# Turning the latent heads' probabilities by halves of the tokens, the first half between the third and fourth output products, the second half two heads to a bank

## The edit

The jobs of the eight latent heads' turns are cut otherwise. For the first half of the tokens, heads 16 to 19 go into one bank and heads 20 to 23 into another (`ta` 0 and 1, four transposes each). PE does these between wn2 with its sums and wn3, and ACT copies them in two instructions. For the second half, two heads share a bank (`tb` 4 to 7, four transposes each, one per output chunk), copied by ACT two heads at once. There are still 24 transposes in a layer; of ACT's copies there are six of 512 columns where there were eight of 384. In PE's order `tb` 4 and 5 stand ahead of `attend` 4, and `tb` 6 and 7 ahead of `attend` 5. The chunks get banks of their own: 6, 4, 5 and 6 instead of 6, 6, 6 and 4. On DVE `mix_low` 4 moves up behind `add_branch` 0, `mix_low` 5 behind `add_branch` 1, and `add_branch` 3 moves behind `mix_low` 7.

```diff
-            banks.plan([("mn", l), ("t", l, 16), ("t", l, 17)], mid3)
...
+            for b, n in ((6, ("mn", l)), (4, ("ta", l, 0)), (5, ("ta", l, 1)), (4, ("tb", l, 4)), (5, ("tb", l, 5)),
...
 # ACT
-                transposed(16)
-                transposed(17)
-                for c in range(4, 8):
-                    if c < 7:
-                        transposed(2 * c + 10)
-                        transposed(2 * c + 11)
+                for n in range(2):
+                    b = banks.take(act, ("ta", l, n))
+                    banks.give(act.activation(PTR[:, 4 * n:4 * n + 4, 0:P], two(b[:, :], P), ACT.Copy), ("ta", l, n))
+
+                def late_queries(c):
+                    copy(("tb", l, c), PTR[:, 2 * c - 8:2 * c - 6, P:384])
+
+                late_queries(4)
+                late_queries(5)
+                output(4, p2(l, "mla")[:, 0:1])
+                late_queries(6)
+                late_queries(7)
+                for c in range(5, 8):
                     output(c, p2(l, "mla")[:, c - 4:c - 3])
...
 # DVE
                 add_branch(0)
+                mix_low(4, p2(l, "mla")[:, 0:1])
                 add_branch(1)
-                mix_low(4, p2(l, "mla")[:, 0:1])
+                mix_low(5, p2(l, "mla")[:, 1:2])
                 add_branch(2)
-                mix_low(5, p2(l, "mla")[:, 1:2])
-                add_branch(3)
                 mix_low(6, p2(l, "mla")[:, 2:3])
                 mix_low(7, p2(l, "mla")[:, 3:4])
+                add_branch(3)
                 dve.wait_ge(m_sq, 8 * l + 8)
                 add_squares(dve, squares_out[1], 1, l_pre)
...
 # PE
                     if i == 2:
                         sums(("mn", l), (0,), added, ready=(l_pre, 6 * l + 3))
+                        pe.wait_ge(l_prob, 6 * l + 5)
+                        for n in range(2):
+                            bank = banks.open(pe, ("ta", l, n))
+                            for j in range(4):
+                                ins = pe.transpose(bank[:, j * P:(j + 1) * P], SA0[:, 8 + 4 * n + j, :], const("ident"))
+                            banks.close(ins, ("ta", l, n))
+
+                def turn_late_queries(c):
+                    bank = banks.open(pe, ("tb", l, c))
+                    for j in range(2):
+                        for half in range(2):
+                            a = (2 * j + half) * P
+                            ins = pe.transpose(bank[:, a:a + P], SA1[:, 2 * c + j, half * P:(half + 1) * P],
+                                               const("ident"))
+                    banks.close(ins, ("tb", l, c))
+
                 pe.wait_ge(l_prob, 6 * l + 6)
-                transposes(16)
-                transposes(17)
-                for c in range(4, 8):
-                    if c < 7:
-                        transposes(2 * c + 10)
-                        transposes(2 * c + 11)
+                turn_late_queries(4)
+                turn_late_queries(5)
+                attend(4, (16, 17))
+                turn_late_queries(6)
+                turn_late_queries(7)
+                for c in range(5, 8):
                     attend(c, (2 * c + 8, 2 * c + 9))
```

More of the change, by code:

```diff
@@ L1570, in build @@
             banks.turn = 0
-            banks.plan([("mn", l), ("t", l, 16), ("t", l, 17)], mid3)
-            for c in range(4, 8):
-                if c < 7:
-                    banks.plan([("t", l, 2 * c + 10), ("t", l, 2 * c + 11)], mid3)
-                banks.plan([("o", l, c)], mid3)
-            banks.plan([("mm", l)], mid3)
+            for b, n in ((6, ("mn", l)), (4, ("ta", l, 0)), (5, ("ta", l, 1)), (4, ("tb", l, 4)), (5, ("tb", l, 5)),
+                         (6, ("o", l, 4)), (4, ("tb", l, 6)), (5, ("tb", l, 7)), (4, ("o", l, 5)), (5, ("o", l, 6)),
+                         (6, ("o", l, 7)), (4, ("mm", l))):
+                banks.plan([n], (b,))
             for b in low4:
@@ L2241, in attend @@
                 def attend(c, heads):
-                    for hd in heads:
-                        banks.wait_drained(pe, ("t", l, hd))
                     if c < 4:
+                        for hd in heads:
+                            banks.wait_drained(pe, ("t", l, hd))
                         banks.wait_drained(pe, ("tc", l, c))
+                    else:
+                        banks.wait_drained(pe, ("ta", l, c // 2 - 2))
+                        banks.wait_drained(pe, ("tb", l, c))
                     bank = banks.open(pe, ("o", l, c))
@@ L2418, in layers_pe @@
                         sums(("mn", l), (0,), added, ready=(l_pre, 6 * l + 3))
-                pe.wait_ge(l_prob, 6 * l + 6)
-                transposes(16)
-                transposes(17)
-                for c in range(4, 8):
-                    if c < 7:
-                        transposes(2 * c + 10)
-                        transposes(2 * c + 11)
+                        pe.wait_ge(l_prob, 6 * l + 5)
[12 more added lines that the diff above has]
+                    banks.close(ins, ("tb", l, c))
+                pe.wait_ge(l_prob, 6 * l + 6)
+                turn_late_queries(4)
[4 more added lines that the diff above has]
+                for c in range(5, 8):
                     attend(c, (2 * c + 8, 2 * c + 9))
```

## The program it belongs to

```python
def _causal_attention(q, k, v):
    # q,k (B,S,H,dk), v (B,S,H,dv); blocks of 128 queries
    def block(c):
        s0 = c * ATTN_BLOCK
        qb = lax.dynamic_slice_in_dim(q, s0, ATTN_BLOCK, axis=1)
        s = jnp.einsum('bqhd,bkhd->bhqk', qb, k, preferred_element_type=jnp.float32) * scale
        mask = kpos[None, :] <= (s0 + jnp.arange(ATTN_BLOCK))[:, None]
        p = _masked_softmax(s, mask)
        return jnp.einsum('bhqk,bkhd->bqhd', p.astype(v.dtype), v)

def second_block(x, ...):
    for l in range(DEPTH_2):                      # 2 layers
        h = _rms_norm(x, attn_norm[l])
        ...                                       # projections, o_a = sparse heads
        o_b = _mla(c_q, c_kv, k_r, mla_q_norm[l], w_q_up[l], mla_kv_norm[l], w_kv_up[l], cos_b, sin_b)
        mixed = jnp.concatenate([_rms_norm(o_a, nsa_out_norm[l]), _rms_norm(o_b, mla_out_norm[l])], axis=-1)
        x = x + mixed @ w_out[l]
        h = _rms_norm(x, mlp_norm[l])
        x = x + jnp.square(jax.nn.relu(h @ w_ff1[l])) @ w_ff2[l]
    return _rms_norm(x, final_norm)
```

## Baseline

| | before |
|---|---|
| median of three runs | 1638.81 us (1633.34 to 1640.16) |
| the profiled execution's own time | 1639.89 us |
| its span | 1638.1 us |
| PE busy | 1592.5 us (97%) |
| DVE, ACT, POOL busy | 53%, 56%, 73% |
| mean granted TensorE clock | 0.996 |
| stretch of the change, layer 0 | 1116 to 1132 us of the span |
| stretch of the change, layer 1 | 1427 to 1443 us of the span |

### Profiler output for the unedited kernel

The page is one execution under the profiler, slowest core; times in us unless marked ns, Lnnn a source line. Parts: engine busy times, 40 slices in busy tenths (PEclk is TensorE's granted clock), DMA queues, the critical chain, the costliest instruction groups (busy, mean ns, idle before and its releaser), DMA issues.

```text
span 1638.1 us, 32070 instructions
## 1 busy us (share of the span) xinstructions
PE 1592.5 (97%) x12800; PEld 1462.3 (89%) x12800; DVE 873.3 (53%) x1817; ACT 917.7 (56%) x1552; POOL 1194.0 (73%) x500
## 2 busy tenths in 40 slices
PE   7999999999999999999999999999999999999998
PEld 7987899999999998888888888868999997799997
DVE  6798446992366667777611114878320078762101
ACT  7576565445444445555566666566664366666533
POOL 5664777988877787778788888315988870369885
PEclk9999999999999999999999999999999999999999
DMA  7443555665655555555666666522666663146663
GB/s 256 148 130 95 189 182 158 191 193 181 181 180 175 175 177 170 177 171 172 195 193 191 190 191 197 172 89 91 196 193 196 193 228 129 55 146 202 196 194 110
DMA packets 79891, 280.42 MB, mean 171 GB/s; under 512 B 8704, under 2 KB 9472, under 8 KB 79488
## 3 DMA queue, kind: packets, MB, share of 16 engines
q1 hardware_dynamic: 79744, 278.38, 54.0%
HBM read 277.30 MB, written 1.05 MB: 170 GB/s over the span
## 4 chain that ended last, share of the span: by engine, by line
PE 86%; DVE 7%; ACT 3%; POOL 2%; issue 2%; DMA 0%; DVEq 0%; SPq 0%; ACTq 0%; POOLq 0%
PE ps L2772 15%; PE ps L2128 13%; PE ps L2441 11%; PE ps L2750 7%; PE ps L2779 7%; PE ps L2751 7%; PE ps L2755 7%; PE ps L563 7%; POOL wl L213 1%; PE ps L2736 1%; PE ps L2738 1%; DVE small L1930 1%; PE ps L2262 1%; DVE attention L1926 1%; ACT attention L1729 1%
## 5 line engine op out<-in xcount | busy, mean ns | idle before, releaser
L2550 POOL TENSOR_TENSOR wl<-slots,wh 128x1024 fp32r<-128x1024 f32 x256 | 619.1, 2420 | 131.0 <-ACT wh L2488 128.4
L213 POOL TENSOR_TENSOR wl<-slots,wh 128x1024 fp32r<-128x1024 f32 x178 | 430.1, 2422 | 268.1 <-ACT wh L199 267.6
L2488 ACT ACTIVATE wh<-slots 128x1024 fp32r<-128x1024 f32 x256 | 271.9, 1062 | 356.8 <-issue 235.3
L199 ACT ACTIVATE wh<-slots 128x1024 fp32r<-128x1024 f32 x178 | 188.5, 1060 | 162.3 <-PE ps L2441 63.5
L2750 PE MATMUL ps<-xh,wh 128*128 128x256 f32 x1024 | 245.5, 281 | 0.0
L2751 PE MATMUL ps<-xl,wh 128*128 128x256 f32 x1024 | 242.4, 278 | 0.0
L2751 PEld LDWEIGHTS ps<-xl,wh 128*128 128x128 f32 x1024 | 193.0, 189 | 0.0
L2750 PEld LDWEIGHTS ps<-xh,wh 128*128 128x128 f32 x1024 | 192.9, 188 | 0.1
L213 POOL TENSOR_TENSOR third_lo<-slots,third_hi 128x1024 fp32r<-128x1024 f32 x58 | 141.1, 2433 | 28.5 <-ACT third_hi L199 28.3
L2772 PE MATMUL ps<-wh,xh 128*128 128x512 f32 x508 | 160.4, 397 | 0.0
L2772 PE MATMUL ps<-wh,xl 128*128 128x512 f32 x508 | 157.9, 392 | 0.0
(11 more groups left out here) (437 smaller groups left out, 3390.4 us busy)
## 6 DMA issues: line engine op xcount, KB each, us to landing
slots<-w SPq DMA_DIRECT2D x252, 512.0 KB, 3.6
slots<-wu SPq DMA_DIRECT2D x128, 512.0 KB, 3.5
slots<-wv SPq DMA_DIRECT2D x128, 512.0 KB, 3.5
arena<-bias SPq DMA_DIRECT2D x1, 2048.0 KB, 9.5
layer<-w SPq DMA_DIRECT2D x4, 512.0 KB, 4.6
attention<-w SPq DMA_DIRECT2D x4, 512.0 KB, 6.3
h<-xT SPq DMA_DIRECT2D x4, 256.0 KB, 6.7
arena<-keys SPq DMA_DIRECT2D x1, 1024.0 KB, 7.0
```

Of the source, the lines that this page charges most:

```text
L199: act.activation(self.hi[self.place[n]], self.slots[:, u % SLOTS, :], ACT.Copy).then_inc(self.rounded, 1)
L213: pool.tensor_tensor(self.lo[self.place[n]], self.slots[:, self.order[n] % SLOTS, :], self.hi[self.place[n]].bitcast(F32), ALU.subtract).t ...
L2488: act.activation(whv[:, r % 2, :], slots_v[:, r % SLOTS, :], ACT.Copy).then_inc(w_hi, 1)
L2550: pool.tensor_tensor(wlv[:, r % 2, :], slots_v[:, r % SLOTS, :], whv[:, r % 2, :].bitcast(F32), ALU.subtract).then_inc(w_lo, 1)
```

## Timing with the edit

About level: a run takes 0.28% more time than it did.

The changed kernel took 1638.95 us (median of 20 runs, 1634.80 to 1644.63), the kernel before 1635.26 us (median of 20, 1631.53 to 1643.56). The ratio is 1.0028 with a 95% interval of 1.0015 to 1.0041, so 2.5 to 6.7 us more. In a later session the same changed kernel came out at 1.0003 (0.9991 to 1.0015, 12 runs). The forecast was 1640.0 us, or 1.2 us more than before. The first session says that the change loses, and the second cannot tell it from no change. How much it loses needs more than the medians, since single executions of one kernel differ by 10 us and more. So the trace comes first.

The account below looks back on a forecast made before the run. PE bounds the kernel (86% of the span), but DVE's sum of squares releases `mm`. `mm` delays of 0.44 and 0.73 us make 1.2 us on 1638.81: 1640.0 us, range 1634 to 1644.5.

Parts of the forecast that it names:

- The formula: Layer 0: `mm` = 1120.48 + 6.92 + DVE's waits + 2.19; the change can move only the waits.
- 6.92: DVE's work ahead of `add_squares`: four branches at 1.34 us and four `mix_low` at 0.39 us, unchanged.
- DVE's waits: DVE standing still ahead of `mix_low` 4 (1.45 us) and `mix_low` 5 (0.57 us): 2.02 us instead of 1.58.
- a last step: From the start of `add_squares` on DVE to `mm` on PE: 2.19 us, unchanged by the change.
- PE's side: PE in layer 0: `attend` 4 0.72 us later, `attend` 5 about where it was, wm0 1.63 us earlier.
- The copies of the first half: ACT's two new copies behind the root end by 1119.74, hidden in 1.10 us idle; chance of not hidden 0.05.
- The idle of PE: PE, done early with wm0, sits idle for about 2.3 us ahead of `mm`.
- The size of `mm`'s delay: `mm` comes 0.44 us later in layer 0 and 0.73 us later in layer 1, 1.2 us in sum.
- What would show it: Right: `mm` 15.4 to 15.8 us behind `mn`, idle 2 to 2.5; wrong: under 14.8, under 1, or clock under 1.00.
- The clock: Rival: PE's idle ahead of `mm` drops the clock, 1.7 us a layer more, 1641.7 to 1643.4 us; chance 0.22.
- DVE keeps up: Rival: chunks come before DVE needs them, no waits, `mm` 1.58 and 1.29 us earlier, 1635.9 us; chance 0.13.
- The most that the change can give here: Gain over both layers if DVE never waits: 2.9 us less, 1635.9 us.

Follow-up runs that it names:

- The crossing of PE's and DVE's orders: New PE/ACT with DVE's old order 0.9988, with `add_branch` 3 behind squares 0.9978; kernel before with DVE's new order 0.9995, with `add_branch` 3 behind squares 0.9998.
- Both filled kernels: Changed kernel plus 14 unread matmuls per layer ahead of `mm`: 1.0036; changed kernel plus an extra DVE reduction and 26 such matmuls: 1.0057.
- the wide one: Changed kernel plus one unread DVE reduction ahead of the sum of squares in each layer, widening PE's idle ahead of `mm`: 1.0041.

## Looking back

### Why the prediction was right, and where it was off

- **The number, and luck in it.** 1638.95 us lies close to the 1640.0, but that is in part luck. The 1640.0 was 1.2 us on top of 1638.81, the median of three runs; 20 runs put the kernel before at 1635.26. The change itself measured 2.5 to 6.7 us in the first session, more than the 1.2, and -1.5 to 2.5 in the second, which takes it in.
- **Where the time of the layer is decided.** The formula `mm` = first branch + 6.92 + DVE's waits + a last step held in the changed kernel (1113.83 + 6.92 + 2.23 + 2.06 = 1125.04). DVE went from 1113.83 to 1122.98, that is 9.15 us with 2.23 us of waits, where I had 2.02 and before there were 1.58. As the waits are what is left of the 9.15, the sum alone proves little; but they lie where they were forecast, 1.68 us ahead of `mix_low` 4 and 0.54 ahead of `mix_low` 5 (forecast 1.45 and 0.57). The crossing of PE's and DVE's orders shows that this is a cause and not only a sum.
- **PE's side.** `attend` 4 was forecast 5.45 us behind `mn`, measured 5.39; `attend` 5 7.75 and 7.68; wm0 9.94 and 9.78. The copies of the first half were hidden as forecast. The idle of PE was forecast at 2.3 us and measured 1.84 and 1.82.
- **The size of `mm`'s delay.** Forecast 0.44 and 0.73 us, measured 0.23 and 0.51. `mm` came 0.21 us sooner than forecast: the step from the start of the squares to `mm` took 2.06 us instead of 2.19, and the chunks came up to 0.08 sooner. That DVE began its branches 4.14 us behind `mn` in layer 0 instead of 4.43 changed nothing, since the wait for `mix_low` 4 grew by as much. The larger forecast for layer 1 took its 14.83 us for a property of the layer; it was PE's pace ahead of `mn`.
- **The signs.** By what was written under "What would show it", `mm` at 15.35 and the idle of 1.84 lie just outside their ranges (15.4 to 15.8, 2 to 2.5), and well inside the bounds of being wrong (14.8 and 1). One sign of being wrong did come: a granted clock under 1.00 in the 4 us behind `mm`, in layer 0.
- **The clock.** I gave it 0.22 as a rival, at 1.7 us a fall. It happened, in layer 0 of the first profile (1.53 us); in three profiled executions of the changed kernel it fell behind one of six gaps. With a gap of 2.76 us it fell behind both, with the gap filled behind none. So it belongs on top of the forecast in some executions, and I should have carried it as a part of the mean. The clock of the timed runs was lower by 0.0005 in the session in which both kernels can be compared, which is 0.8 us of work at full speed; but that is hardly clear of noise, since the kernel with branch 3 behind the squares, which has no such gap, was 0.0004 below its neighbour. In the first session the clock shows in the single times: of the 13 runs of the changed kernel under 1642 us, the five with a mean clock of 0.993 took 1637.9 to 1639.7 us and the five with 0.995 or 0.996 took 1634.8 to 1637.2.
- **What is left over.** Waits of 0.7 us and falls of 0.8 us (second session) to 2.5 us (first session; an estimate, with its 0.9944 against the 0.9959 that the kernel before had in another session) make 1.5 to 3.2 us; the first session measured 2.5 to 6.7 and the second -1.5 to 2.5. The two sessions also differ by how often an execution is long. In the first, 7 of 20 runs of the changed kernel took 1642 us or more, and one of 20 of the kernel before; in the second none of 12, and 4 of 35 of the kernel before. The mean clock of the seven long runs is 0.994 to 0.996, so their length is not the clock. The four executions of 1641 us and more that have a profile (kernels with the filling, the wide gap or both) each had one or both MLPs at the slower pace; that it was so in the long timed runs without a profile is likely and not shown. Both filled kernels and the wide one were above 1641 us in 8 of 12 timed runs, the changed kernel beside them in none of 12. That is too much for chance, so the edits go with it, but by what they do it stays open, and so does whether the change itself does it: its first session says so and its second does not.
- **The rival "DVE keeps up"** happened in no kernel: DVE's waits never went to nothing. With DVE's old order they fell from 1.58 to 0.61 us, and `mm` came 1.0 us sooner, not 1.58. The 1.79 and 1.49 us with `add_branch` 3 behind the squares lie near the forecast of 1.58 and 1.29 by chance: there 1.34 us of the branch went out of the sum, and the waits were 1.13 us. "The most that the change can give here" was so by its own order of DVE only.

### What to carry to other kernels

When a stretch is freed on one engine, follow the chain to the instruction that releases the next stage; here that was a sum on DVE, and the 1.8 us that PE won ahead of wm0 only moved its waiting. An engine that runs in program order should not meet a wait while independent work stands behind the waiting instruction: put that work ahead of it, or, if it is not needed until later, behind the result that others wait for, where the engine will stand still anyway. For changes of a few us, compare the distance between two marks of the same execution; the medians of whole runs would have needed many more runs to tell most of these kernels apart. And see that both marks hang on the same chain: here `mn` moved by 0.30 us against DVE's work with PE's pace alone.

### What the runs showed of the hardware

- An idle of PE of 1.8 us ahead of a small product was followed by the lower clock (granted 0.50 and 0.64 in windows of 2 us) in one case of six; one of 2.76 us in two of two; idles of 1.48 and 1.53 us in none of two. With matmuls in the gap it did not come in any of ten cases (0.23 to 0.27 us of idle left ahead of `mm` in four of them, none in six). A fall cost 1.5 to 1.6 us here.
- At a granted clock of 1.00 the same dense stream of matmuls ran at 179 or at 172 per 20 us, one or the other for a whole MLP of an execution: 6.7 us for one MLP. In the short stretch from `mm` to the MLP two paces in the same ratio show as 8.99 or 8.68 us (0.94 or 0.91 us for eight matmuls). Instructions of ACT and DVE kept their durations. What chooses between the paces is not known from these runs. They explain 6.7 of 12.6 us between two executions of one kernel, and the granted clock does not show them.
